# Scores of four heads between the query products, a first choice of a single head, and x of group 0 turned beside the folds

## The edit

The query products of the first four heads are followed at once by these heads' scores, then come the other four heads' products and scores; the keys move to the third place of the five chunks in that order. The choice for block 0 is made in four parts, of 1, 1, 2 and 4 heads, and the first part runs ahead of the front of group 1; all other blocks keep two parts of 4 heads. The x of group 0 is scaled before the folds and turned by TensorE after the first of the eight folds. In `topk` every index over four heads becomes one over the heads of the part; the operations stay.

```diff
--- before.py
+++ after.py
@@ -64,6 +64,10 @@
 
 HHALF = PHEADS // 2
 LEAD = 16
+PARTS = [(0, 0, 1), (0, 1, 1), (0, 2, 2), (0, 4, 4)] + [(b, hd, HHALF) for b in range(1, BLOCKS) for hd in (0, HHALF)]
+
+PART_AT = {(b * EXPERTS + hd * TOPK) // 2: n for n, (b, hd, _) in enumerate(PARTS)}
+PARTS_BEFORE = [sum(first < b for first, *_ in PARTS) for b in range(BLOCKS + 1)]
...
-            + [(w["w_pq"], c, WCHUNK) for c in range(4)]
-            + [(w["keys"], 0, PHEADS * PKEYS)])
-
-
-C_CQ, C_CKVR, C_CONV, C_UQ, C_UKV, C_HEAD, C_O, C_A, C_B, C_PQ, C_KEYS = 0, 2, 4, 10, 12, 13, 16, 20, 24, 28, 32
+            + [(w["w_pq"], c, WCHUNK) for c in range(2)]
+            + [(w["keys"], 0, PHEADS * PKEYS)]
+            + [(w["w_pq"], c, WCHUNK) for c in range(2, 4)])
...
+C_CQ, C_CKVR, C_CONV, C_UQ, C_UKV, C_HEAD, C_O, C_A, C_B, C_PQ, C_KEYS = 0, 2, 4, 10, 12, 13, 16, 20, 24, 28, 30
...
+        if (kind, part) == FOLDS[0]:
+            jobs += [(0, "xT", i, "D") for i in range(2 * HB)]
...
-        add("pq", 4, "A")
-        add("ps", 4 * HB, "A")
+        for j in range(2):
+            some("pq", (2 * j, 2 * j + 1), "A")
+            some("ps", [4 * b + 2 * j + c for b in range(HB) for c in range(2)], "A")
...
-        last += [JOB[g, "pq", 1]] * 2 + [JOB[g, "pq", 3]] * 2
-        last += [JOB[g, "ps", 4 * HB - 1]]
+        last += [JOB[g, "pq", 1]] * 2 + [JOB[g, "ps", 4 * HB - 1]] + [JOB[g, "pq", 3]] * 2
...
-                if k % (EXPERTS // 2) == 0:
-                    pool.wait_ge(idx_set, n // (EXPERTS // 2) + 1)
+                if n % 2 == 0 and n // 2 in PART_AT:
+                    pool.wait_ge(idx_set, PART_AT[n // 2] + 1)
...
-            def front(g, work):
+            def enter(g):
...
+            def front(g, work):
+                if g:
+                    take(work, ROOM["x"])
+                    enter(g)
+                    take(work, 2 * HB * ROOM["xT"])
...
+                for j in range(2):
+                    for i in (2 * j, 2 * j + 1):
+                        take(work, ROOM["pq"])
+                        filled(act, g, "pq", i)
+                        act.copy(T2[:, 2 * i:2 * i + 2, :].rearrange("p m t -> p (m t)"), bank(g, "pq", i)).then_inc(act_out, 1)
+                    if g and j == 0:
+                        act.wait_ge(idx_set, PARTS_BEFORE[g * HB])
+                    for b in range(HB):
                         take(work, ROOM["ps"])
-                    filled(act, g, "ps", i)
-                    first = (j % 2 * PHEADS + j // 2 * 4) * PKEYS
-                    act.copy(choice[:, b, first:first + HALFC], bank(g, "ps", i)).then_inc(act_out, 1)
+                        for c in range(2):
+                            i = 4 * b + 2 * j + c
+                            filled(act, g, "ps", i)
+                            first = (c * PHEADS + j * 4) * PKEYS
+                            act.copy(choice[:, b, first:first + HALFC], bank(g, "ps", i)).then_inc(act_out, 1)
...
+            enter(0)
             folds()
...
+            def turn_x(g, i):
+                pe.wait_ge(scaled_set, 2 + g * HB + i // 2 + 1)
+                turn(g, "xT", i, lambda k: xs[:, i // 2, (4 * (i % 2) + k) * P:(4 * (i % 2) + k + 1) * P])
+
             def folds():
                 for n, (kind, part) in enumerate(FOLDS):
+                    if n == 1:
+                        for i in range(2 * HB):
+                            turn_x(0, i)
...
+                if g:
+                    take(work, ROOM["x"])
+                    for i in range(2 * HB):
+                        turn_x(g, i)
+                        take(work, ROOM["xT"])
...
                 keys = chunk(chunk_no(g, C_KEYS))
-                for b in range(HB):
-                    for j in range(2):
+                for j in range(2):
+                    for i in (2 * j, 2 * j + 1):
+                        features(g, "pq", i, [(C_PQ + 3 * j, (2 * i + m) % 4 * P, HALFC) for m in range(2)],
+                                 spaced(work, ROOM["pq"], 16))
+                    if j == 0:
+                        chunk_in(pe, chunk_no(g, C_KEYS))
+                    for b in range(HB):
                         i = 4 * b + 2 * j
                         banks = [open_bank(g, "ps", i + c) for c in range(2)]
                         emptied(pe, g, "pq", 2 * j + 1)
...
+            def topk(part):
+
+                b, first_hd, heads = PARTS[part]
+                emptied(dve, b // HB, "ps", b % HB * 4 + 2 * (first_hd // HHALF) + 1)
+                psc = scores_s[:, b % HB]
+                steps_t, picks_t = steps[b % HB][:, first_hd:first_hd + heads], picks[b % HB][:, first_hd:first_hd + heads]
+                sets = [(c, hd) for c in range(2) for hd in range(heads)]
+                for first in range(0, len(sets), 4):
+                    some = sets[first:first + 4]
...
             def choices():
 
-                for b in range(BLOCKS):
-                    for half in range(2):
-                        yield from topk(b, half)
-                        yield "half"
+                for part in range(len(PARTS)):
+                    yield from topk(part)
+                    yield "part"
+
+            chosen = choices()
+            parts_done = [0]
+
+            def piece(upto):
+
+                if parts_done[0] < upto and next(chosen, None) == "part":
+                    parts_done[0] += 1
 
             def row_work():
-
-                chosen = choices()
-                done = [0]
-
-                def piece(upto):
-                    if done[0] < upto and next(chosen, None) == "half":
-                        done[0] += 1
 
                 for p in range(-LEAD, PAIRS + 5):
                     b, at_pair = p // BLOCK_PAIRS, p % BLOCK_PAIRS
-                    if p >= 0 and at_pair < 28 and at_pair % 2:
-                        piece(2 * b + 2)
-                    if b + 1 < BLOCKS and (b + 1) % HB and 30 <= at_pair < 58 and at_pair % 2 == 0:
-                        piece(2 * b + 3)
-                    if b + 1 < BLOCKS and (b + 1) % HB == 0 and at_pair >= BLOCK_PAIRS - LEAD:
-                        piece(2 * b + 3)
-                    if 0 <= p < PAIRS and at_pair in (0, 30):
-                        assert done[0] >= 2 * b + 1 + at_pair // 30
+                    if p < 0:
+                        piece(2)
+                    elif p < 28:
+                        piece(3 if p < 12 else 4)
+                    elif at_pair < 28 and at_pair % 2:
+                        piece(PARTS_BEFORE[b] + 2)
+                    if 0 <= b and b + 1 < BLOCKS and (b + 1) % HB and 30 <= at_pair < 58 and at_pair % 2 == 0:
+                        piece(PARTS_BEFORE[b + 1] + 1)
+                    if 0 <= b and b + 1 < BLOCKS and (b + 1) % HB == 0 and at_pair >= BLOCK_PAIRS - LEAD:
+                        piece(PARTS_BEFORE[b + 1] + 1)
+                    if p + 2 in PART_AT:
+                        assert parts_done[0] > PART_AT[p + 2]
...
+            def scale_x(g):
+                dve.wait_ge(root_set, 1 + g * 4 + 1)
+                dve.reciprocal(rinv[:, 0:HB], std[:, 0:HB])
+                dve.drain()
+                for b in range(HB):
+                    dve.tensor_scalar(xs[:, b, :], h[:, b, :], rinv[:, b:b + 1], None, ALU.mult).then_inc(scaled_set, 1)
...
+            scale_x(0)
             folds()
...
             front(0, None)
+            while parts_done[0] < 1:
+                piece(1)
             for g in range(1, NG):
                 front(g, work)
```

More of the change, by code:

```diff
@@ L118, in some @@
             jobs.extend((g, stage, i, who) for i in at)
-        add("xT", 2 * HB, "D")
+        if g:
+            add("xT", 2 * HB, "D")
         add("c", 3, "A")
@@ L286, in layer_kernel @@
         hn = own("hn", [P, 3, D])
-        steps = [at(f"steps{s}", where[0] + 8 * s, [P, 2, HHALF, TOPK, TOPK], BF16) for s in range(HB)]
-        picks = [at(f"picks{s}", where[0] + 8 * s + 4, [P, 2, HHALF, TOPK, TOPK], BF16) for s in range(HB)]
+        steps = [at(f"steps{s}", where[0] + 8 * s, [P, PHEADS, TOPK, TOPK], BF16) for s in range(HB)]
+        picks = [at(f"picks{s}", where[0] + 8 * s + 4, [P, PHEADS, TOPK, TOPK], BF16) for s in range(HB)]
         scores_s = own("scores_s", [P, HB, 2 * PHEADS, PKEYS])
@@ L454, in head_scores, with part_gates @@
             return ps[:, i % 2 * 2:i % 2 * 2 + 2, :].rearrange("p a c -> p (a c)")[:, 0:n]
-        def halves(half):
-            return slice(half * EXPERTS // 2, (half + 1) * EXPERTS // 2)
+        def part_gates(part):
+            b, hd, heads = PARTS[part]
+            return gate[:, b % 2, hd * TOPK:(hd + heads) * TOPK]
         def own_rows(n):
@@ L632, in row_work @@
                     b, at_pair = p // BLOCK_PAIRS, p % BLOCK_PAIRS
[L633 to L636, removed]
+                    if p in PART_AT:
+                        part = PART_AT[p]
+                        act.wait_ge(gate_in, part + 1)
```

(125 more changed lines are left out.)

## The computation

```python
def peer_ffn(hn, w_pq, sub_keys, u_experts, v_experts):
    q = (xt @ w_pq).reshape(T, PEER_HEADS, 2, PEER_QDIM // 2)
    s = jnp.einsum('thcd,hcnd->thcn', q, sub_keys).astype(jnp.float32)
    s_top, i_top = lax.top_k(s, PEER_TOPK)
    ...
    best_s, best_pos = lax.top_k(cand_s, PEER_TOPK)
    experts = jnp.take_along_axis(cand_i, best_pos, axis=-1)
    gates = jax.nn.softmax(best_s, axis=-1).astype(hn.dtype)
    ...
        u_sel = jnp.take(u_experts, eb, axis=0)
        a = jax.nn.gelu(jnp.einsum('td,thkd->thk', xb, u_sel)) * gb
        v_sel = jnp.take(v_experts, eb, axis=0)
        return jnp.einsum('thk,thkd->td', a, v_sel)
```

## Baseline

| | us |
|---|---|
| median of 3 runs | 3455.32 |
| lowest and highest | 3436.71 and 3483.33 |
| profiled execution, its time | 3463.16 |
| profiled execution, its span | 3461.4 |
| TensorE busy | 2774.2 (80%) |
| VectorE busy | 2215.6 (64%) |
| GpSimd busy | 1212.4 (35%) |
| ScalarE busy | 943.2 (27%) |
| gathers, share of 16 DMA engines | 76.4% |

### Its profile

The page is one execution under the profiler, slowest core; times in us unless marked ns, Lnnn a source line. Parts: engine busy times, 40 slices in busy tenths (PEclk is TensorE's granted clock), DMA queues, the critical chain, the costliest instruction groups (busy, mean ns, idle before and its releaser), DMA issues.

```text
span 3461.4 us, 26935 instructions
## 1 busy us (share of the span) xinstructions
PE 2774.2 (80%) x8208; PEld 1493.5 (43%) x8208; DVE 2215.6 (64%) x5180; ACT 943.2 (27%) x2167; POOL 1212.4 (35%) x1051
## 2 busy tenths in 40 slices
PE   8888878788888788888888788798888666666666
PEld 7665455353335354453335354463335222222222
DVE  1121157786775767876765857776775877777765
ACT  1122121382322221472322221471422121112111
POOL 0000013344334433333333433333443445454453
PEclk9997989899999899999999889899998888998888
DMA  6322369999999999999999999899999999999998
GB/s 240 137 91 91 128 236 390 385 420 415 399 415 403 379 407 399 380 397 371 397 406 416 383 384 389 347 353 391 408 414 381 416 398 406 427 419 413 408 427 347
DMA packets 187440, 1247.28 MB, mean 360 GB/s; under 512 B 22048, under 2 KB 31264, under 8 KB 41376
## 3 DMA queue, kind: packets, MB, share of 16 engines
q0 software_dynamic: 147456, 1073.81, 76.4%
q1 hardware_dynamic: 36384, 154.98, 11.5%
q10 hardware_dynamic: 3456, 16.78, 1.2%
HBM read 1224.77 MB, written 20.71 MB: 360 GB/s over the span
## 4 chain that ended last, share of the span: by engine, by line
PE 47%; DMA 29%; DVE 14%; ACT 4%; issue 4%; DVEq 2%; POOL 1%; ACTq 0%; SPq 0%; POOLq 0%
DMA rows<-in_experts,idx 24%; PE ps L897 24%; PE ps L930 8%; PE ps L916 5%; DVE rows L1283 4%; DVE acc_v L1294 2%; DMA wbuf<-in_w_conv 2%; PE ps L948 2%; PE ps L1082 1%; ACT diag L654 1%; DMA wbuf<-in_w_pq 1%; PE ps L1053 1%; PE ps L961 1%; PE ps L966 1%; PE ps L881 1%
## 5 line engine op out<-in xcount | busy, mean ns | idle before, releaser
L897 PE MATMUL ps<-rows,diag 128*128 128x512 f32 x3072 | 1616.7, 671 | 490.7 <-ACT diag L654 490.2
L608 POOL DMA_INDIRECT rows<-in_experts,idx x1024 | 1208.7, 1180 | 2220.6 <-PE ps L897 1628.0
L1283 DVE CUSTOM_DVE_ANT_0 rows<-rows,hn 128x1024 f32<-128x1024 f32 x1024 | 1249.5, 1223 | 681.1 <-DMA rows<-in_experts,idx 665.3
L897 PEld LDWEIGHTS ps<-rows,diag 128*128 128x128 f32 x3072 | 634.3, 214 | 1322.8 <-issue 678.8
L654 ACT ACTIVATE diag<-ident,weight 128x128 f32<-128x128 f32 x768 | 280.2, 396 | 1247.9 <-DVE weight L1335 1224.4
L930 PE MATMUL ps<-T,wbuf 128*128 128x256 f32 x1600 | 395.5, 400 | 84.5 <-DMA wbuf<-in_w_conv 42.8
L930 PEld LDWEIGHTS ps<-T,wbuf 128*128 128x128 f32 x1600 | 318.6, 201 | 186.5 <-issue 50.8
L916 PE MATMUL ps<-wbuf,T 128*128 128x512 f32 x768 | 356.2, 603 | 11.4 <-DMA wbuf<-cross_a 3.1
L1294 DVE SCALAR_TENSOR_TENSOR acc_v<-rows,weight,acc_v 128x1024 f32<-128x1024 f32 x256 | 327.9, 1281 | 0.0
L658 ACT ACTIVATE gelu<-dots 128x2 f32<-128x2 f32 x512 | 104.0, 203 | 642.5 <-DVE dots L1283 641.4
L916 PEld LDWEIGHTS ps<-wbuf,T 128*128 128x128 f32 x768 | 146.8, 193 | 197.4 <-issue 179.3
(11 more groups left out here) (200 smaller groups left out, 1794.5 us busy)
## 6 DMA issues: line engine op xcount, KB each, us to landing
wbuf<-in_w_conv SPq DMA_DIRECT2D x24, 1024.0 KB, 9.8
wbuf<-in_w_o SPq DMA_DIRECT2D x16, 1024.0 KB, 9.0
wbuf<-cross_a SPq DMA_DIRECT2D x16, 1024.0 KB, 11.8
wbuf<-cross_b SPq DMA_DIRECT2D x16, 1024.0 KB, 10.1
wbuf<-in_w_pq SPq DMA_DIRECT2D x16, 1024.0 KB, 9.2
rows<-in_experts,idx POOLq DMA_INDIRECT x1024, 10.0
wbuf<-in_w_cq SPq DMA_DIRECT2D x8, 768.0 KB, 10.4
wbuf<-in_w_ckvr SPq DMA_DIRECT2D x8, 576.0 KB, 6.3
```

What stands on the lines that cost most here:

```text
L608: pool.indirect_dma_start(out=rows[n % RR][:], out_offset=None, in_=w["experts"][:, :], in_offset=bass.IndirectOffsetOnAxis(ap=idx[:, b % ...
L897: mm = pe.matmul(ps[:, 6 + half, :], diag[:, m % DIAGS, :], rows[n % RR][:, D + half * HALFC:D + (half + 1) * HALFC], start=(k == 0), stop ...
L1283: dve.tensor_tensor_reduce(out=rows[n % RR][:, 0:D], in0=rows[n % RR][:, 0:D], in1=hn[:, b % 3, :], scale=1.0, scalar=0.0, op0=ALU.mult, o ...
```

## On the chip

Change in run time: -0.52%.

The changed kernel takes 3441.96 us (median of 20 runs, 3428.32 to 3456.15) beside 3457.8 us for the kernel before (also 20 runs): a ratio of 0.9948 with a 95% interval of 0.9932 to 0.9964, about 16 us less.

The account below looks back on a forecast made before the run. Gathers of expert rows bound the kernel from the first gather on; ahead of that, TensorE's chain of the first group. Minus 6, minus 5, plus 3, plus 0 to 6: about 8 us faster, 3447 us, likely 3427 to 3466.

Parts of the forecast that it names:

- Little of the earlier first gather lasts, since the ninth waits for TensorE's first weighted row: At the gather start: first gather 44 us earlier, near 431 us, but the ninth waits for TensorE's first weighted row.
- The wait for convolution weights shrinks by perhaps 5 of its 9.48 us: Ahead of TensorE's first weighted row: weights queued 9.48 us behind the first gathers; perhaps 5 us of that goes.
- x gives about 6 us: In group 0: turning x beside the folds leaves only 3.68 us of transposes, so about 6 us go.
- The two late query chunks cost 3 us more, in each group, and 0 to 6 us in later groups: Both later query chunks come free together, so TensorE's 4.18 us wait grows by some 3 us in each group.
- Its last term, 0 to 6 us for the later groups: In the groups after the first: plus 0 to 6 us in the forecast's sum.
- The fear on the other side: In the gather phase late query chunks starve TensorE some 10 us more in three groups; ring runs dry, about 3478 us.

Follow-up runs that it names:

- the turns left out: Changed kernel with LEAD 8 in place of 16 for the start of group 1 alone, each engine skipping eight turns of row work: 3441.95 us, ratio 0.9943.

## Looking back

### Why the prediction was right in its direction, and short in its size

The gathers fill a ring of eight row buffers, and the ninth has to wait until TensorE's first product with a gathered row (the first weighted row) frees one of them. The main cause of the measured 16 us: about 10 us come from turning the x of group 0 beside the folds, and the other 6 us or so from the first eight gathers no longer colliding with the convolution weights of group 1. With the move of x alone the kernel took 3449.28 us beside 3459.64 for the kernel before. With the whole change, but the first gather held back to 464.05 us, it took 3448.28 us, as if x alone had been moved; its ratio to the kernel before is 0.9970, against 0.9948 with the gather where the change puts it (the two intervals overlap; the wait for the weights, below, does not leave it to them). The 52.5 us by which the first gather starts earlier are not worth 52.5 us, since GpSimd then sits for 50.61 us until TensorE's first weighted row frees a buffer.

The steps of the prediction, one by one:

- **Little of the earlier first gather lasts, since the ninth waits for TensorE's first weighted row.** This held, and it was the step that mattered: the first gather came 52.5 us earlier (44 were forecast), the ninth 21.0 us, and the median time fell by 15.8 us.
- **The wait for convolution weights shrinks by perhaps 5 of its 9.48 us.** This held. The 9.48 us are the load of the weights, of which TensorE stood idle for 6.28 us; after the change the load took 4.72 us and TensorE was idle for 1.53. When the first gather was held back to its old place the load took 9.67 us again, so the collision with the eight gathers is shown as its cause. Between the profiles with the gather early and held back, the load makes 5.0 us and the slower first matmuls behind it 1.6, together the 6 us or so above. With the early gather TensorE's first weighted matmuls also ran faster, after the shorter pause: the first eight took 3.43 us, against 4.54 us with the gather held back. The Trainium skill, page "DMA: Bandwidth & Descriptors", section "Queues, rings and completion order", says that a DMA engine takes turns between the queues that have work for it. The trace agrees: the load of the weights took twice as long while gathers were under way.
- **x gives about 6 us.** This term was mis-sized. In place of 5.27 us idle, 3.68 us of transposes and 0.78 us of waiting, 1.91 us remain, as the transposes run at full clock beside the folds: 7.8 us, not 6. And the latents behind them gained too, which the prediction had not seen: their first 48 matmuls took 12.99 us before, at a granted clock of 0.82 after the pause, and 10.37 us after the change, at 1.00 (the chains of waits of the two kernels, in this order, are below). Together 10.4 us; with x moved alone the ninth gather came 10.7 us earlier.

```profile
143.31 12.99 PE ps L930 x48
```

```profile
135.31 10.37 PE ps L945 x48
```

- **The two late query chunks cost 3 us more, in each group, and 0 to 6 us in later groups.** This step failed: no wait grew. TensorE's wait of 4.18 us in group 0 became two of 2.39 and 0.66 us (together 3.6 to 4.1 us in the other kernels with the new order); 2.06 us of scores now stand between the chunks' release and their first use. In the three later groups TensorE's waits for these chunks shrank as well, as the waits of TensorE from 500 to 2750 us show (total, times, longest; first the kernel before, then the changed one):

```profile
PE ps L930 <- DMA wbuf<-in_w_pq: 16.2, 3, 5.9
```

```profile
PE ps L945 <- DMA wbuf<-in_w_pq: 5.8, 3, 2.8
```

That these later waits are shorter is not seen in the time: the kernel with the first gather held back has them short too (5.9 us in total), and took 3448.28 us, within the noise of the 3449.28 with x moved alone, where they are long (16.3 us).

The forecast of 8 us was therefore too small by two terms: some 4 us missing from x with the clock behind it, and a cost of 3 us that never came. Its last term, 0 to 6 us for the later groups, never came either; by its own terms the sum was 2 to 8 us, and the forecast took the upper end. The range of 3427 to 3466 us was wide enough to hold no change at all (3457.8 us), so that the time fell into it says little of the mechanism. One shorter wait was in no term: with the first choice in smaller parts, TensorE waited 3.90 in place of 5.89 us for VectorE at the x of group 1; what that is worth in time is not shown. The fear on the other side, that the late chunks starve TensorE in every group for 3478 us, rested on the same step and fell with it.

What stays open: the first weighted row of TensorE can be placed 8 steps earlier, which moved the ninth gather to 458.12 or 465.67 us, but both kernels that did so ended at the change's time, one because VectorE was crowded by the choice for block 2, one because the turns left out thinned the rows. No kernel with an earlier first row and neither drawback was tried, so whether any of the 50.61 us can be had is not known.

### What to carry to other kernels

When a stream is fed through a ring of buffers, ask what frees the first buffer, not only when the first transfer can start: here, filling the ring 52.5 us earlier was worth only some 6 us, what it took off the queues at a worse moment. Work that one engine does alone in a pause of TensorE can cost twice, as it did here: 5.27 us of pause, and 4.4 us more in the transposes and matmuls behind it, which ran at a lower clock. A change that only moves work in a fixed order can be judged by the n-th transfer, followed through both runs, as long as the drift of single profiles (here 2 to 7 us) is kept in mind: its lead shows where a gain is made and where it is lost.

### What the runs showed of the hardware

A pause of 5.27 us cost more than itself, since TensorE then ran at a lower clock. Windows of the transposes of x and of the first latents, first in the kernel before (stretch, length, busy us of PE, PEld, DVE, ACT and POOL, then granted clock, DMA share and GB/s):

```profile
138.80:142.60 3.80, 3.68 (x16) 3.27 (x16) 2.77 (x5) 0.00 (x0) 0.00 (x0) 0.50 0.15 60
143.30:156.30 13.00, 12.99 (x49) 11.09 (x50) 0.00 (x0) 1.33 (x3) 0.00 (x0) 0.82 0.00 0
```

The same work in the changed kernel:

```profile
36.80:38.70 1.90, 1.90 (x19) 1.84 (x17) 1.64 (x3) 0.00 (x0) 0.00 (x0) 1.00 0.42 78
...
135.20:145.70 10.50, 10.50 (x50) 9.25 (x49) 0.69 (x1) 1.33 (x3) 0.00 (x0) 1.00 0.45 156
```

Behind the pause the transposes run at a granted clock of 0.50, which is the level of 1.2 GHz, and the latents have a mean of 0.82 between the two levels (0.64 in the 6.7 us from 143.3 us on); with no pause ahead both run at 1.00, which is 2.4 GHz. The Trainium skill, page "TensorE: Matmul & The Clock Gate", section "What's actually happening", says that the clock is set by how busy TensorE has lately been. The trace agrees.
